# Gated expert rows transposed in 32x32 blocks on VectorE, with wider weight loads and down rows permuted to match

## The chip, the core and the metric

The kernel runs on one core of a Trainium2 chip. Its time is the device time of one execution in microseconds; the lower the better. The engines that matter here are TensorE (PE in the profile; PEld is its weight load), VectorE (DVE), ScalarE (ACT), SyncE (SP), whose queue issues the weight loads, and the 16 DMA engines that carry them from HBM to SBUF.

## The reference, cut to what is computed

The program runs four transformer layers on 256 tokens of width 1024, all in float32. The second layer's feed-forward part is a mixture of eight experts, of which each token uses two:

```python
def moe_swiglu(h, router_w, router_b, w_gate, w_up, w_down):
    logits = h @ router_w + router_b
    top_vals, top_idx = lax.top_k(logits, 2)
    top_w = softmax(top_vals)
    combine = sum(one_hot(top_idx, 8) * top_w[..., None], axis=-2)
    y = 0
    for e in range(8):
        y += combine[..., e:e+1] * ((silu(h @ w_gate[e]) * (h @ w_up[e])) @ w_down[e])
    return y
```

w_gate and w_up of one expert are 1024 x 3584, w_down is 3584 x 1024. That is 44 MB of weights for one expert, and 352 MB for the eight.

## The kernel before

**Order.** The layers follow each other; each engine has its own program, written out by hand, and the engines meet at semaphores. The eight experts run one after another (`moe`, `expert`). For each expert up to 96 tokens are gathered by a product with a 0/1 matrix (`gather`, L1352), so that `ex_hT` holds them as 8 chunks of 128 features by 96 tokens, in three groups of 32 tokens (`GROUPS`, `GROUP`).

**Strips.** A product with 32 tokens as the stationary operand writes 32 partitions of a PSUM bank, and four such products run beside each other, each writing its own 32 (`psum[32 * q:32 * q + 32, ...]`). Such a place is called a strip, and q is its number.

**Gate and up** (`gate_up`, L1397). A job is a pair of a block of 256 hidden columns and a token group; 14 x 3 = 42 jobs go into 11 rounds of four strips, ten whole ones (each strip 256 columns of gate and 256 of up, 512 in all) and one with strips of half the width. So the four strips of a round hold different blocks of columns and different groups. A round's result has tokens on the partitions. ScalarE takes the silu of the gate half (L1843), VectorE multiplies it with the up half into `ex_hb` (L2417).

**Turn** (`turn`, L1412, L764). The down projection needs hidden features on the partitions. TensorE transposes the round's 128x256 tile in two 128x128 transposes into PSUM, and ScalarE copies them into `ex_ff` (L1837, `turned`). The turn of round r - 1 stands in TensorE's program after the products of round r. The last round's turn, one transpose, stands after the first seventh of the down projection.

**Down** (`down`, L1425). Seven parts of four chunks of 128 hidden features; the stationary operand is 128 features by 32 tokens of `ex_ff`, the moving one 512 columns of the down weights. After the fourth part the next expert's tokens are gathered. The result is scaled, and after the first round of the next expert it is scattered back with a second 0/1 product (`scatter`, L1374).

**Weights.** SP issues the loads in order into seven slots of 2 x 1024 KB (four of `ring`, named sb_weights in the profile, three in the arena). An expert takes 21 loads: 14 for gate and up (one load is 512 of the 1024 rows by 512 columns, of gate and of up, in runs of 512 columns, 2 KB), and 7 for down (512 rows each, in runs of 4 KB). Every transfer covers 128 partitions. A load waits for its slot to be free (`claim`), and TensorE frees a slot with the last product that reads it (`LAST_READ`). Before its first product with a load TensorE waits for it (`arrived`).

Of the kernel before, what the change touches and what calls it, by code (L numbers as in the profile page):

```python
# [17 lines left out]
P = 128  # L18
D = 1024
# [91 lines left out]
JOBS = [(bh, g) for bh in range(FFE // GU) for g in range(GROUPS)]  # L111
ROUNDS = -(-len(JOBS) // 4)


def strips_of(r):

    jobs = JOBS[4 * r:4 * r + 4]
    if len(jobs) == 4:
        return [(bh, g, 0, GU) for bh, g in jobs]
    return [(bh, g, lo, P) for lo in (0, P) for bh, g in jobs]  # L120


def gu_slot(bh, k):

    return 2 * (bh // 2) + k // 4


LAST_READ = {}
for _r in range(ROUNDS):
    for _k in range(KC):  # L130
        for _q, (_bh, _, _, _) in enumerate(strips_of(_r)):
            LAST_READ[gu_slot(_bh, _k)] = (_r, _k, _q)
LAST_READ = {at: n for n, at in LAST_READ.items()}

# [50 lines left out]
def program(nc, a, out, stages):  # L185

    ctx = ExitStack()
    with ctx:
# [96 lines left out]
        ex_ff = part(hT_flat, 0, 2, len(JOBS) * GROUP)  # L285
# [133 lines left out]
        hb_turned_e = sem("expert_hb_turned")  # L419
# [131 lines left out]
        moe_down = a["moe_w_down"][0].rearrange("e (k p) n -> e p k n", p=P)  # L551
# [8 lines left out]
        slot_k2048 = [r[:, :, :].rearrange("p k n -> p (k n)").rearrange("p (k n) -> p k n", n=2048) for r in ring]  # L560
        slot_gu = [w.rearrange("p k (h n) -> p k h n", h=2) for w in slot_k1024]

        @block.sync
        def _(sp):
# [52 lines left out]
            def moe(batch):  # L617

                def expert(e):
                    for s in range(21):  # L620
                        j, rank = s % 7, s // 7
                        claim(j, e * 3, rank)
                        if s == SLOTS:

                            sp.wait_ge(x_ready, start_x(1) + TX)
                        if s < 14:
                            u, half = divmod(s, 2)
                            for h, w in enumerate((moe_gate, moe_up)):
                                sp.dma_start(slot_gu[j][:, :, h, :],
                                             w[bass.ds(e, 1), :, 4 * half:4 * half + 4, u * 512:(u + 1) * 512])\  # L630
# [117 lines left out]
        def _(pe):  # L748
# [629 lines left out]
            def moe(batch):  # L1378
# [4 lines left out]
                def expert(first=False, last=False):  # L1383
                    here = set()

                    def arrived(n):
                        if n not in here:
                            here.add(n)
                            pe.wait_ge(landed[n % 7], c.up(landed[n % 7], 32))

                    def gate_up(r):
                        for k in range(KC):
                            for q, (bh, g, lo, w) in enumerate(strips_of(r)):
                                n = gu_slot(bh, k)
                                arrived(n)
                                lo += (bh % 2) * GU
                                mm = pe.matmul(psum[32 * q:32 * q + 32, r % 2, 0:2 * w],  # L1397
                                               ex_hT[:, k, g * GROUP:(g + 1) * GROUP],
                                               slot_gu[n % 7][:, k % 4, :, lo:lo + w], start=(k == 0), stop=(k == KC - 1))
                                if (r, k, q) in LAST_READ:  # L1400
                                    done = freed[LAST_READ[r, k, q] % 7]
                                    if (k, q) == (KC - 1, 3):
                                        owed.append(done)
                                    else:
                                        mm.then_inc(done, 1)
                        mm.then_inc(gu_done_e, 1)

                    def turn(r):
                        pe.wait_ge(hb_done_e, c.up(hb_done_e))
                        if r >= 2:  # L1410
                            pe.wait_ge(ff_ready_e, c.up(ff_ready_e))
                        for h in range(strips_of(r)[0][3] // P):  # L1412
                            tr = transpose(psum[:, 4 + r % 2, h * P:(h + 1) * P], ex_hb[:, r % 2, h * P:(h + 1) * P])
                            if h == 0 and r < ROUNDS - 1:
                                tag(tr)
                        tr.then_inc(hb_turned_e, 1)

                    def down(s):

                        j = (14 + s) % 7  # L1420
                        arrived(14 + s)

                        def part_of(q, bank, k, g, n, start, stop):
                            lo = (GROUPS * (k // 2) + g) * GROUP
                            return pe.matmul(psum[32 * q:32 * q + 32, bank, :], ex_ff[:, k % 2, lo:lo + GROUP],  # L1425
                                             slot_k1024[j][:, k % 4, n * 512:(n + 1) * 512], start=start, stop=stop)
                        for k in range(4 * s, 4 * s + 4):
                            for q in range(4):
                                mm = part_of(q, 2, k, q % 2, q // 2, k == 0, k == 27)
                            if k % 2:  # L1430
                                for q in range(4):
                                    mm = part_of(q, 3, k - 1 + q % 2, 2, q // 2, k == 1, k == 27)
                        if s < 6:
                            mm.then_inc(freed[j], 1)
                        else:
                            mm.then_inc(ex_y_done, 1)
                            owed.append(freed[j])

                    for r in range(ROUNDS):
# [4 lines left out]
                        if r:  # L1444
                            turn(r - 1)
                        if r == 2:
                            if not first:
                                pe.wait_ge(y_added, c.at(y_added))
                            turn_pick()
                    for s in range(7):  # L1450
                        down(s)
                        if s == 0:
                            turn(ROUNDS - 1)
                        if s == 3 and not last:
                            gather()
                        if s == 5:
                            pe.wait_ge(ff_ready_e, c.up(ff_ready_e, 2))
# [5 lines left out]
                if batch:  # L1463
                    with pe.Fori(0, E_) as e:
                        c.begin(e, (picked, 1), (ex_act, 1), (ex_dve, 1), (hb_done_e, ROUNDS), (ff_ready_e, ROUNDS),
                                (ex_y_copied, 1), (pick_wT_ready, 1), (y_added, 1), *[(landed[j], 96) for j in range(7)])
# [66 lines left out]
        def _(act):  # L1533
# [288 lines left out]
            def moe(batch):  # L1822
# [9 lines left out]
                def expert(last=False):  # L1832

                    def turned(r):
                        act.wait_ge(hb_turned_e, c.up(hb_turned_e))
                        w = strips_of(r)[0][3] // 2
                        act.activation(ex_ff[:, :, r * P:r * P + w],  # L1837
                                       psum[:, 4 + r % 2, 0:2 * w].rearrange("p (h t) -> p h t", h=2), ACT.Copy)\
                            .then_inc(ff_ready_e, 1)
                    for r in range(ROUNDS):  # L1840
                        act.wait_ge(gu_done_e, c.up(gu_done_e))
                        w = strips_of(r)[0][3]
                        act.activation(ex_sg[:, r % 2, 0:w], psum[:, r % 2, 0:w], ACT.Silu).then_inc(silu_done_e, 1)  # L1843
                        if r:
                            turned(r - 1)
                    turned(ROUNDS - 1)
# [3 lines left out]
                if batch:  # L1850
                    with act.Fori(0, E_) as e:
                        c.begin(e, (gathered, 1), (gu_done_e, ROUNDS), (hb_turned_e, ROUNDS))
# [50 lines left out]
        def _(dve):  # L1903
# [478 lines left out]
            def moe(batch):  # L2382
# [30 lines left out]
                def expert(e, first=False, last=False):  # L2413
                    for r in range(ROUNDS):
                        w = strips_of(r)[0][3]
                        dve.wait_ge(silu_done_e, c.up(silu_done_e))
                        TT(ex_hb[:, r % 2, 0:w], ex_sg[:, r % 2, 0:w], psum[:, r % 2, w:2 * w], ALU.mult).then_inc(hb_done_e, 1)  # L2417
                        if r == 0 and not first:
# [16 lines left out]
                if batch:  # L2435
                    with dve.Fori(0, E_) as e:
                        c.begin(e, (moe_link, 1), (gathered, 1), (pick_turned, 1), (silu_done_e, ROUNDS), (scattered, 2),
# [110 lines left out]
```

## Time and profile before

| | |
|---|---|
| median of 3 runs | 3033.21 us (3028.47 to 3035.98) |
| the profiled execution's own time | 3029.22 us |
| its span, first to last instruction | 3027.4 us |
| TensorE busy | 2889.6 us, 95% |
| the eight experts | from about 590 to 1574 us of the span |
| granted clock of TensorE, mean | 0.967 |

The span is cut into stretches by time. A granted clock of 1.00 is TensorE's 2.4 GHz, 0.5 its other level, 1.2 GHz. "DMA share" is the mean busy share of the 16 DMA engines; their packets overlap a little, so that it can be over 1.

### The profile page before, as it was taken

To read this page: it belongs to the slowest core of one execution; us is meant where nothing else is said; L and a number is where in the kernel's file an instruction comes from. 1 tells how busy PE (TensorE), PEld (TensorE's weight loads), DVE (VectorE), ACT (ScalarE), POOL (GpSimd) and SP (SyncE) were. 2 spreads that over 40 slices of the span, in tenths; PEclk is the share of its full clock that TensorE was granted. 3 is DMA by queue.
4 is the path that set the end of the run, shared out by engine and by line. 5 is a ranking of instruction groups with operands and counts; after the bars stand their busy time and mean duration, and the time that the engine had idled before them with its cause. 6 is when DMAs were issued, how large, how long until landed. Compare 5 with 4: busy or idle time off the path is not lost.

```text
span 3027.4 us, 39471 instructions
## 1 busy us (share of the span) xinstructions
PE 2889.6 (95%) x17906; PEld 1386.6 (46%) x17906; DVE 608.1 (20%) x1540; ACT 464.1 (15%) x997; POOL 3.8 (0%) x22
## 2 busy tenths in 40 slices
PE   6899989899999999999999997899999999978999
PEld 4457636433333333333334446444444444455784
DVE  2510016300010010100112228410000033354000
ACT  1110010200000010000013433210000023422000
POOL 0000000000000000000000000000000000000000
PEclk9999999799999999999999997899999999988999
DMA  8867685499999999999971120034342231121442
GB/s 301 318 222 251 247 315 215 169 348 345 392 344 353 389 343 391 348 349 387 341 269 56 56 70 17 1 111 165 113 167 104 104 108 56 56 84 57 139 150 72
DMA packets 290506, 630.03 MB, mean 208 GB/s; under 512 B 12153, under 2 KB 93421, under 8 KB 277918
## 3 DMA queue, kind: packets, MB, share of 16 engines
q1 hardware_dynamic: 290222, 627.29, 56.0%
q8 instruction: 142, 2.33, 0.3%
q0 software_dynamic: 112, 0.17, 0.0%
q14 instruction: 30, 0.25, 0.0%
HBM read 626.37 MB, written 1.05 MB: 207 GB/s over the span
## 4 chain that ended last, share of the span: by engine, by line
PE 91%; DVE 4%; DMA 1%; ACT 1%; issue 1%; SPq 1%; POOL 0%; POOLq 0%; DVEq 0%; ACTq 0%
PE banks L1397 19%; PE banks L1266 17%; PE banks L1029 10%; PE banks L1425 10%; PE banks L1306 10%; PE banks L764 3%; PE banks L960 3%; PE banks L1242 3%; PE banks L782 2%; PE banks L834 2%; PE banks L922 2%; PE banks L1085 1%; PE banks L845 1%; PE banks L1352 1%; PE banks L1374 1%; DVE sb_gate_bc L2245 1%
## 5 line engine op out<-in xcount | busy, mean ns | idle before, releaser
L1266 PE MATMUL banks<-sb_hT,sb_weights 128*128 128x256 f32 (+1 forms) x1792 | 529.9, 456 | 0.0
L1266 PEld LDWEIGHTS banks<-sb_hT,sb_weights 128*128 128x128 f32 x1792 | 338.6, 190 | 191.6 <-issue 162.7
L1397 PE MATMUL banks<-sb_weights,sb_arena 128*32 128x512 f32 x3072 | 369.6, 594 | 1.6 <-ACT sb_arena L1827 1.6
L1029 PE MATMUL banks<-sb_weights,sb_hT 128*128 128x512 f32 x736 | 323.6, 596 | 7.3 <-ACT sb_arena L1660 7.3
L1306 PE MATMUL banks<-sb_weights,sb_arena 128*128 128x512 f32 x704 | 305.7, 594 | 1.1 <-DMA sb_weights<-ffn_w_down 1.1
L1397 PE MATMUL banks<-sb_arena 128*32 128x512 f32 (+1 forms) x2560 | 285.8, 551 | 0.0
L1029 PEld LDWEIGHTS banks<-sb_weights,sb_hT 128*128 128x128 f32 x736 | 139.1, 191 | 172.9 <-issue 164.4
L1306 PEld LDWEIGHTS banks<-sb_weights,sb_arena 128*128 128x128 f32 x704 | 132.6, 190 | 169.1 <-issue 167.1
L1397 PEld LDWEIGHTS banks<-sb_weights,sb_arena 128*32 128x32 f32 x3072 | 102.3, 110 | 213.4 <-issue 211.7
L1425 PE MATMUL banks<-sb_weights,sb_hT 128*32 128x512 f32 x1536 | 168.1, 593 | 0.0
L1397 PEld LDWEIGHTS banks<-sb_arena 128*32 128x32 f32 x2560 | 85.7, 110 | 150.4 <-issue 140.7
L2417 DVE TENSOR_TENSOR sb_arena<-sb_arena,banks 128x256 f32<-128x256 f32 (+1 forms) x88 | 36.0, 409 | 559.3 <-ACT sb_arena L1843 559.3
L2317 DVE TENSOR_TENSOR sb_arena<-sb_arena,banks 128x256 f32<-128x256 f32 (+1 forms) x56 | 28.9, 517 | 550.3 <-ACT sb_arena L1789 550.3
L1843 ACT ACTIVATE sb_arena<-banks 128x256 f32<-128x256 f32 (+1 forms) x88 | 33.0, 375 | 682.2 <-PE banks L1397 682.2
L1425 PE MATMUL banks<-sb_arena,sb_hT 128*32 128x512 f32 x1152 | 125.2, 593 | 0.0
L782 PE MATMUL banks<-sb_weights,sb_cond 128*32 128x512 f32 x768 | 93.9, 616 | 14.2 <-DMA sb_weights<-ada_w 14.2
L1789 ACT ACTIVATE sb_arena<-banks 128x256 f32<-128x256 f32 (+1 forms) x56 | 25.8, 461 | 528.1 <-PE banks L1266 528.1
L1425 PEld LDWEIGHTS banks<-sb_weights,sb_hT 128*32 128x32 f32 x1536 | 48.3, 110 | 107.6 <-issue 106.7
L960 PE MATMUL banks<-sb_weights,sb_mixT 128*128 128x512 f32 x192 | 88.7, 622 | 1.4 <-ACT sb_mixT L1723 1.4
L764 PEld LDWEIGHTS banks<-sb_ident,sb_arena 128*128 128x128 f32 (+2 forms) x358 | 43.3, 157 | 88.2 <-issue 78.0
L1242 PE MATMUL banks<-sb_weights,sb_hT 128*128 128x512 f32 x192 | 83.4, 592 | 0.0
L764 PE MATMUL banks<-sb_ident,sb_arena 128*128 128x128 f32 (+2 forms) x358 | 72.6, 312 | 9.0 <-DMA sb_arena<-conv_w 5.0
(257 smaller groups left out, 2120.0 us busy)
## 6 DMA issues: line engine op xcount, KB each, us to landing
sb_weights<-moe_w_gate SPq DMA_DIRECT2D x64, 1024.0 KB, 9.6
sb_weights<-moe_w_up SPq DMA_DIRECT2D x64, 1024.0 KB, 11.9
sb_weights<-moe_w_down SPq DMA_DIRECT2D x64, 1024.0 KB, 9.1
sb_weights<-ada_w SPq DMA_DIRECT2D x48, 1024.0 KB, 9.3
sb_weights<-w_mod SPq DMA_DIRECT2D x48, 1024.0 KB, 8.7
sb_arena<-moe_w_gate SPq DMA_DIRECT2D x48, 1024.0 KB, 7.0
sb_arena<-moe_w_up SPq DMA_DIRECT2D x48, 1024.0 KB, 9.2
sb_arena<-moe_w_down SPq DMA_DIRECT2D x48, 1024.0 KB, 10.1
```

Of the source, the lines that this page charges most:

```text
L764: return pe.transpose(dst, src, ident[0:n, 0:n])
L782: mm = pe.matmul(psum[32 * q:32 * q + 32, bank, :], cond[:, k, :], slot_k2048[j][:, kk, q * 512:(q + 1) * 512], start=(k == 0), stop=(k == ...
L834: mm = pe.matmul(place(ch), ring[j][:, k, ch * P:(ch + 1) * P], hT[:, k, 0:T * P], start=(k == 0), stop=(k == KC - 1))
L922: mm = pe.matmul(psum[:, out_bank(L, n, t), :], mixT[:, k, t * P:(t + 1) * P], ring[w[n]][:, k, :], start=(k == 0), stop=(k == 4))
L960: mm = pe.matmul(psum[:, out_bank(L, n, t), :], mixT[:, k, t * P:(t + 1) * P], ring[j[n]][:, k, :], start=(k == 0), stop=(k == KC - 1))
L1029: mm = pe.matmul(dst, hT[:, k, t * P:(t + 1) * P], ring[j][:, k, :], start=(k == 0), stop=(k == KC - 1))
L1242: mm = pe.matmul(psum[:, n, :], hT[:, k, t * P:(t + 1) * P], ring[js[b]][:, k, :], start=(k == 0), stop=(k == KC - 1))
L1266: mm = pe.matmul(dst, ring[j][:, k, lo:lo + P], hT[:, k, 0:T * P], start=(k == 0), stop=(k == KC - 1))
L1306: mm = pe.matmul(psum[:, bank, :], ffT[:, 8 * kb + k, t * P:(t + 1) * P], ring[j][:, k, :], start=(kb == 0 and k == 0), stop=(kb == 2 and ...
L1397: mm = pe.matmul(psum[32 * q:32 * q + 32, r % 2, 0:2 * w], ex_hT[:, k, g * GROUP:(g + 1) * GROUP], slot_gu[n % 7][:, k % 4, :, lo:lo + w], ...
L1425: return pe.matmul(psum[32 * q:32 * q + 32, bank, :], ex_ff[:, k % 2, lo:lo + GROUP], slot_k1024[j][:, k % 4, n * 512:(n + 1) * 512], star ...
L2417: TT(ex_hb[:, r % 2, 0:w], ex_sg[:, r % 2, 0:w], psum[:, r % 2, w:2 * w], ALU.mult).then_inc(hb_done_e, 1)
```

## The change

Four things are changed together, all in the experts.

- **Rounds.** A round is now one token group by 1024 hidden columns: strip q takes columns 256 q to 256 q + 255 of the unit, for gate and up. Units 0 to 2 have 1024 columns, three rounds each (one for each group), unit 3 has 512 columns and three rounds of half the width: 12 rounds, `round_of(r)`.
- **Transposes.** TensorE's `turn` and ScalarE's copy are gone. VectorE transposes the product tile in 32x32 blocks straight from `ex_hb` into `ex_ff`. Such a transpose stays within 32 partitions, so strip q's columns end up on partitions 32 q to 32 q + 31.
- **Weights of gate and up.** The first 12 loads are 256 rows by 1024 columns, in runs of 4 KB; the two loads of unit 3 stay as they were.
- **Weights of down.** The rows must lie where the transposed features lie: feature 256 q + 32 i + c of a unit on partition 32 q + c in chunk i. Each of the seven loads is now four transfers, one for each strip, to 32 partitions each (512 KB).

TensorE waits for `hb_done_e` of the round two before ahead of each round from the third on, for nine `ff_ready_e` ahead of the down projection and for the last three ahead of its seventh part. VectorE waits for its own last transpose ahead of each product, and for the product ahead of the transpose. The four loads of a unit are freed in the third of its rounds, one after two chunks each.

```diff
+ROUNDS = 12
+def round_of(r):
+    return (r // GROUPS, r % GROUPS, GU) if r < 9 else (3, r - 9, P)
+def gu_load(s, k):
+    return 4 * s + k // 2 if s < 3 else 12 + k // 4
+def ff_at(kc, g):
+    s, i = divmod(kc, 8)
+    return 256 * (GROUPS * s + g) + GROUP * i if s < 3 else 2304 + P * g + GROUP * i
...
-        ex_ff = part(hT_flat, 0, 2, len(JOBS) * GROUP)
+        ex_ff = part(hT_flat, 0, 28 * GROUPS * GROUP)
...
-        moe_down = a["moe_w_down"][0].rearrange("e (k p) n -> e p k n", p=P)
+        moe_down_sets = [a["moe_w_down"][0][:, D * u:min(D * u + D, FFE), :].rearrange("e (q i c) n -> e q c i n", q=4, c=GROUP)
+                         for u in range(4)]
...
-                        if s < 14:
-                            u, half = divmod(s, 2)
+                        if s < 12:
+                            u, quarter = divmod(s, 4)
+                            for h, w in enumerate((moe_gate, moe_up)):
+                                sp.dma_start(slot_wide[j][:, :, h, :],
+                                             w[bass.ds(e, 1), :, 2 * quarter:2 * quarter + 2, u * D:(u + 1) * D])\
+                                    .then_inc(landed_of(L)[j], 16)
+                        elif s < 14:
...
-                            lo = 4 * (s - 14)
-                            for h in range(2):
-                                sp.dma_start(slot_k1024[j][:, 2 * h:2 * h + 2, :],
-                                             moe_down[bass.ds(e, 1), :, lo + 2 * h:lo + 2 * h + 2, :])\
-                                    .then_inc(landed_of(L)[j], 16)
+                            u, half = divmod(s - 14, 2)
+                            for q in range(4):
+                                rows = moe_down_sets[u][bass.ds(e, 1), q, :, 4 * half:4 * half + 4, :]
+                                sp.dma_start(slot_k1024[j][32 * q:32 * q + 32, :, :], rows).then_inc(landed_of(L)[j], 16)
...
                     def gate_up(r):
+                        u, g, w = round_of(r)
+                        if r >= 2:
+                            pe.wait_ge(hb_done_e, c.up(hb_done_e))
                         for k in range(KC):
+                            n = gu_load(u, k)
+                            arrived(n)
+                            for q in range(4):
+                                cols = slice(w * q, w * (q + 1))
+                                wts = slot_wide[n % 7][:, k % 2, :, cols] if u < 3 else slot_gu[n % 7][:, k % 4, :, cols]
                                 mm = pe.matmul(psum[32 * q:32 * q + 32, r % 2, 0:2 * w],
+                                               ex_hT[:, k, g * GROUP:(g + 1) * GROUP], wts,
+                                               start=(k == 0), stop=(k == KC - 1))
...
-                        if r:
-                            turn(r - 1)
...
+                    pe.wait_ge(ff_ready_e, c.up(ff_ready_e, ROUNDS - 3))
                     for s in range(7):
+                        if s == 6:
+                            pe.wait_ge(ff_ready_e, c.up(ff_ready_e, 3))
                         down(s)
                         if s == 0:
-                            turn(ROUNDS - 1)
+                            pe.wait_ge(hb_done_e, c.up(hb_done_e, 2))
...
                         dve.wait_ge(silu_done_e, c.up(silu_done_e))
+                        dve.wait_ge(ff_ready_e, c.at(ff_ready_e))
                         TT(ex_hb[:, r % 2, 0:w], ex_sg[:, r % 2, 0:w], psum[:, r % 2, w:2 * w], ALU.mult).then_inc(hb_done_e, 1)
+                        dve.wait_ge(hb_done_e, c.up(hb_done_e))
+                        lo = ff_at(8 * u, g)
+                        dve.transpose(ex_ff[:, lo:lo + w], ex_hb[:, r % 2, 0:w]).then_inc(ff_ready_e, 1)
```

## Rows read from the trace of the kernel before

**Rows 1.** The page: its head and the busy time of each engine.

```profile
span 3027.4 us, 39471 instructions
PE 2889.6 (95%) x17906; PEld 1386.6 (46%) x17906; DVE 608.1 (20%) x1540; ACT 464.1 (15%) x997; POOL 3.8 (0%) x22
```

**Rows 2.** Table of stretches: one expert, all eight. Columns as in its first line.

```profile
core 0: us, PE busy (x) PEld busy (x) DVE busy (x) ACT busy (x) POOL busy (x), PEclk, DMA share, GB/s
...
835.00:957.00 122.00, 122.00 (x1120) 40.24 (x1115) 11.41 (x28) 9.16 (x26) 0.00 (x0) 1.00 0.97 363
...
590.00:1574.00 984.00, 979.63 (x8938) 327.36 (x8939) 95.54 (x244) 83.07 (x224) 0.00 (x0) 1.00 0.95 357
```

**Rows 3.** Chain of waits in order of time, first expert (start us, us, what).

```profile
600.68 13.94 PE banks L1397 x128
...
659.66 7.00 PE banks L1397 x64
666.67 0.37 PE banks L764 x2
667.04 7.00 PE banks L1397 x64
674.04 0.37 PE banks L764 x2
674.41 3.59 PE banks L1397 x64
...
683.66 0.26 PE banks L764
...
718.82 6.92 PE banks L1397 x62
...
840.57 6.92 PE banks L1397 x62
```

**Rows 4.** Waits in one expert, 835 to 957 us (total us, times, longest).

```profile
ACT sb_arena L1843 <- PE banks L1397: 88.3, 11, 21.1
DVE sb_arena L2417 <- ACT sb_arena L1843: 69.8, 11, 7.4
```

**Rows 5.** Waits of SP's load queue in the same stretch.

```profile
SPq L629 <- PE banks L1397: 34.6, 6, 13.1
SPq L629 <- PE banks L1425: 29.5, 6, 7.8
SPq L635 <- PE banks L1397: 24.2, 4, 10.2
```

**Rows 6.** Table of stretches by what the loads carry; columns as in rows 2.

```profile
560.00:590.00 30.00, 18.71 (x72) 12.87 (x70) 13.47 (x45) 7.58 (x17) 2.30 (x3) 0.69 0.83 289
600.00:610.00 10.00, 9.32 (x88) 2.89 (x92) 0.82 (x3) 2.30 (x4) 0.00 (x0) 1.00 0.07 24
...
620.00:633.00 13.00, 13.00 (x120) 4.14 (x116) 1.44 (x3) 1.45 (x4) 0.00 (x0) 1.00 1.05 387
662.00:676.00 14.00, 14.00 (x144) 4.61 (x140) 0.84 (x2) 1.45 (x4) 0.00 (x0) 1.00 1.03 411
850.00:858.00 8.00, 8.00 (x70) 2.17 (x66) 1.90 (x2) 0.00 (x0) 0.00 (x0) 1.00 0.26 80
5.00:12.00 7.00, 2.04 (x12) 0.68 (x16) 0.00 (x0) 0.00 (x0) 0.00 (x0) 1.00 1.01 425
17.50:23.50 6.00, 1.02 (x8) 0.00 (x0) 1.83 (x4) 4.06 (x7) 0.00 (x0) 0.87 1.01 354
```

**Rows 7.** DMA view, 17.5 to 23.5 us: packets by size.

```profile
DMA packets 341, 2.13 MB, mean 354 GB/s; under 512 B 30, under 2 KB 93, under 8 KB 93
```

**Rows 8.** Groups of instructions by line and shape, 835 to 957 us.

```profile
L2417 DVE TENSOR_TENSOR sb_arena<-sb_arena,banks 128x256 f32<-128x256 f32 x10 | 4.2, 421 | 66.3 <-ACT sb_arena L1843 66.3
L1837 ACT ACTIVATE sb_hT<-banks 128x256 f32<-128x256 f32 x10 | 3.9, 385 | 0.1
...
L2456 DVE TENSOR_TENSOR sb_x<-sb_x,banks 128x1024 f32<-128x1024 f32 x2 | 2.4, 1221 | 1.5 <-PE banks L1374 1.5
...
L2417 DVE TENSOR_TENSOR sb_arena<-sb_arena,banks 128x128 f32<-128x128 f32 x1 | 0.3, 289 | 3.4 <-ACT sb_arena L1843 3.4
```

**Rows 9.** SP's queue in order of time: issues (start us, us).

```profile
9.62 4.54 SPq L569 DMA_DIRECT2D sb_arena<-conv_w  x2
...
611.22 0.37 SPq L629 DMA_DIRECT2D sb_weights<-moe_w_gate  x1
611.63 0.51 SPq L629 DMA_DIRECT2D sb_weights<-moe_w_up  x1
```

**Rows 10.** TensorE in order of time: end of the last down projection.

```profile
1551.59 15.63 PE L1425 MATMUL banks<-sb_arena,sb_hT 128*32 128x512 f32 x144
```

More of the change, by code:

```diff
@@ L110 @@
 BATCHES = -(-SEQ // CAP)
[L111 to L133, printed above, removed]
+ROUNDS = 12
[6 more added lines that the diff above has]
+    return 256 * (GROUPS * s + g) + GROUP * i if s < 3 else 2304 + P * g + GROUP * i
 def shape_constants():
@@ L560, in program @@
         slot_k2048 = [r[:, :, :].rearrange("p k n -> p (k n)").rearrange("p (k n) -> p k n", n=2048) for r in ring]
+        slot_wide = [w.rearrange("p k n -> p (k n)").rearrange("p (k h n) -> p k h n", h=2, n=D) for w in slot_k1024]
         slot_gu = [w.rearrange("p k (h n) -> p k h n", h=2) for w in slot_k1024]
@@ L625, in expert @@
                             sp.wait_ge(x_ready, start_x(1) + TX)
-                        if s < 14:
-                            u, half = divmod(s, 2)
+                        if s < 12:
[5 more added lines that the diff above has]
+                        elif s < 14:
+                            half = s - 12
                             for h, w in enumerate((moe_gate, moe_up)):
                                 sp.dma_start(slot_gu[j][:, :, h, :],
-                                             w[bass.ds(e, 1), :, 4 * half:4 * half + 4, u * 512:(u + 1) * 512])\
+                                             w[bass.ds(e, 1), :, 4 * half:4 * half + 4, 3 * D:FFE])\
                                     .then_inc(landed_of(L)[j], 16)
                         else:
-                            lo = 4 * (s - 14)
-                            for h in range(2):
-                                sp.dma_start(slot_k1024[j][:, 2 * h:2 * h + 2, :],
-                                             moe_down[bass.ds(e, 1), :, lo + 2 * h:lo + 2 * h + 2, :])\
-                                    .then_inc(landed_of(L)[j], 16)
+                            u, half = divmod(s - 14, 2)
+                            for q in range(4):
+                                rows = moe_down_sets[u][bass.ds(e, 1), q, :, 4 * half:4 * half + 4, :]
+                                sp.dma_start(slot_k1024[j][32 * q:32 * q + 32, :, :], rows).then_inc(landed_of(L)[j], 16)
                 if batch:
@@ L1388, in arrived @@
                             here.add(n)
-                            pe.wait_ge(landed[n % 7], c.up(landed[n % 7], 32))
+                            pe.wait_ge(landed[n % 7], c.up(landed[n % 7], 32 if n < 14 else 64))
                     def gate_up(r):
+                        u, g, w = round_of(r)
+                        if r >= 2:
+                            pe.wait_ge(hb_done_e, c.up(hb_done_e))
                         for k in range(KC):
[L1393 to L1396, printed above, removed]
-                                mm = pe.matmul(psum[32 * q:32 * q + 32, r % 2, 0:2 * w],
[L1398 to L1405, printed above, removed]
@@ L1406, in gate_up @@
-                        mm.then_inc(gu_done_e, 1)
[L1408 to L1416, printed above, removed]
+                            n = gu_load(u, k)
@@ L1418, in down @@
+                            if g == GROUPS - 1:
+                                if k == KC - 1:
+                                    owed.append(freed[n % 7])
+                                elif gu_load(u, k + 1) != n:
+                                    mm.then_inc(freed[n % 7], 1)
+                        mm.then_inc(gu_done_e, 1)
                     def down(s):
@@ L1429, in down @@
                                 mm = part_of(q, 2, k, q % 2, q // 2, k == 0, k == 27)
+                                if k == q == 0:
+                                    tag(mm)
                             if k % 2:
@@ L1465, in moe @@
                         c.begin(e, (picked, 1), (ex_act, 1), (ex_dve, 1), (hb_done_e, ROUNDS), (ff_ready_e, ROUNDS),
-                                (ex_y_copied, 1), (pick_wT_ready, 1), (y_added, 1), *[(landed[j], 96) for j in range(7)])
+                                (ex_y_copied, 1), (pick_wT_ready, 1), (y_added, 1), *[(landed[j], 128) for j in range(7)])
                         expert()
@@ L1832, in expert @@
                 def expert(last=False):
[L1834 to L1839, printed above, removed]
                     for r in range(ROUNDS):
                         act.wait_ge(gu_done_e, c.up(gu_done_e))
-                        w = strips_of(r)[0][3]
+                        w = round_of(r)[2]
                         act.activation(ex_sg[:, r % 2, 0:w], psum[:, r % 2, 0:w], ACT.Silu).then_inc(silu_done_e, 1)
-                        if r:
-                            turned(r - 1)
-                    turned(ROUNDS - 1)
                     if not last:
@@ L1851, in moe @@
                     with act.Fori(0, E_) as e:
-                        c.begin(e, (gathered, 1), (gu_done_e, ROUNDS), (hb_turned_e, ROUNDS))
+                        c.begin(e, (gathered, 1), (gu_done_e, ROUNDS))
                         expert()
@@ L2436, in moe @@
                     with dve.Fori(0, E_) as e:
-                        c.begin(e, (moe_link, 1), (gathered, 1), (pick_turned, 1), (silu_done_e, ROUNDS), (scattered, 2),
+                        c.begin(e, (moe_link, 1), (gathered, 1), (pick_turned, 1), (silu_done_e, ROUNDS), (hb_done_e, ROUNDS), (ff_ready_e, ROUNDS), (scattered, 2),
                                 (y_added, 1), (ex_y_done, 1))
```

12 lines of the change are left out of this document (6 added, 6 removed).

## Prediction

> **What bounds the kernel now.** I read the head of the page first: TensorE is busy 95% of the span [rows 1]. The change touches only the eight experts, so the next view is the table of stretches: in one expert (835 to 957 us) TensorE is busy for the whole stretch at full clock, and the DMA engines are busy too, 0.97 at 363 GB/s [rows 2]. Two resources are near their ends at once, and the question for this change is which of them an expert waits for. The chain of waits answers for the kernel as it is: it runs through TensorE alone, 7.00 us of a round, 0.37 us of transposes, the next round, down to the down projection [rows 3]. One expert begins at 718.82, the next at 840.57 (the first round after each down projection), so an expert costs 121.75 us. No wait of a compute engine for a load stands among the waits of that stretch; the largest are ScalarE for TensorE and VectorE for ScalarE [rows 4]. The load queue on SP waits the other way round, for TensorE to free slots: 88.3 us in its three largest rows [rows 5].
>
> How far the loads are from being the bound comes from stretches with one kind of load in flight. Runs of 2 KB (gate and up) move at 387 GB/s with the engines' share at 1.05, runs of 4 KB (down) at 411 with 1.03; in the hole at 850 to 858 us, with every slot full, 80 GB/s move [rows 6]. A load is 2 x 1024 KB = 2.097 MB and an expert has 21: 14 of gate and up, 29.36 MB, 75.9 us at 387; 7 of down, 14.68 MB, 35.7 us at 411. Together 111.6 us of loading inside 121.75 us. The reader should see that the loads have 10 us of slack per expert and no more: slower loads take over the end long before anything else does.
>
> **TensorE's part.** The change removes 21 transposes per expert and their waits. With a turn in between, rounds start 7.375 us apart (7.00 + 0.37); the first two, with none in between, took 13.94 us, 6.97 each [rows 3]. Ten turns therefore give 10 x 0.40 = 4.0 us, the single transpose in the down projection 0.26 us [rows 3]. The matrix work stays: 10 rounds of 512 columns and one of 256 become 9 and 3, and half a round took 3.59 us [rows 3], so two halves for one whole cost 7.18 - 7.00 = 0.2 us. Net -4.1 us; if the drain at a round's end goes as well, 10 x (7.00 - 6.97) more, 0.3 us. I take -4.3 us per expert, -34 us for eight. So TensorE alone would need 117.4 us per expert.
>
> **ScalarE and VectorE.** ScalarE loses 11 copies of 385 ns [rows 8], which nothing waited long for: gain nothing. VectorE gains 12 block transposes. The trace has none; the nearest row is the product of the same 128x256 tile, 421 ns [rows 8]. Bounds: 289 ns, the 128x128 product, and 1.22 us, the dearest VectorE operation of this stage, a 128x1024 sum [rows 8]. I take 0.42. VectorE then does product and transpose, 0.84 us, after 0.385 of ScalarE, 1.2 us a round. New on TensorE: from the third round on it waits for the product of the round two before. That was ready more than a whole round earlier, even among half rounds of 3.59 us, and the first down load waits for the ninth round's transpose, which ends while three half rounds run. New on VectorE: it waits for its own last transpose before the next product and for the product before the transpose; queued behind are the sum of the scattered rows, the copy of the turned picks and the next expert's pick columns, each of which has a round or more to go. Cost nothing; the cover is the 69.8 us that VectorE waits for ScalarE [rows 4], and at the upper bound, 12 x 0.8 = 10 us more per expert, the cover still holds.
>
> **SP.** Down loads go from 14 issues to 28 per expert, and each new one still passes the same slot claims in order. One issue takes 0.37 to 0.51 us [rows 9], so 14 x 0.44 = 6 us of SP's time, inside its 88 us of waits [rows 5]. Slots are now freed in bursts: the four loads of a unit all in the third of its rounds, 1.7 us apart. Three slots are left to load ahead, 15.3 us at 411 GB/s, against two rounds, 13.9 us: about even, so the hole of 8 us becomes shorter, not longer. Nothing.
>
> **The loads themselves** decide. Twelve of the 14 gate and up loads get 4 KB runs, priced at 411 instead of 387: 25.17 MB in 61.2 us, the last two 10.8 us, 72.0 instead of 75.9. The down loads keep 4 KB runs, but each is now four transfers, each to 32 partitions, where every large load in the trace covers 128. No row shows a large load to a quarter of the partitions. Bound below: the engines set the rate, whatever the partitions, and 14.68 MB take 35.7 us at 411. Bound above: a partition takes no more than it does now, 411 / 4 = 103 GB/s, 142.5 us. The nearest row is far away: the two loads of conv_w to 31 partitions, 31 rows of 1.5 KB each, 95 KB in all, which pass among large loads between 17.5 and 23.5 us (93 - 30 = 63 packets of 512 B to 2 KB [rows 7], 62 of them its rows of 1.5 KB). There 354 GB/s move, between 5 and 12 us 425, at a share of 1.01 both times [rows 6]; 71 GB/s for 6 us are 426 KB lost for 95 KB carried, so these bytes cost 5.5 times their size. SP's issue of the two took 4.54 us [rows 9], where that of a large load takes 0.37 to 0.51: the queue was pushing back. The row lies on the slow side, but with short runs and few bytes, so I do not take it whole: I take the middle of the two bounds in ratio, the root of 411 x 103, 206 GB/s, half the present rate. The down loads then take 71.3 us.
>
> The Trainium skill weighs in here, "SBUF — State Buffer", section on the DMA port swizzle: partitions 0 to 31 reach 8 of 16 ports, 189 GB/s measured at 1 MiB, 218 as the limit, and two transfers on different halves issued together gain 6%, so the four quarters would not make each other good. Read by the row alone (share 1.03, engines the limit) the sum is 2995; by the page's figures it would be an estimate of 3162 (218) to 3245 (189). No run here shows it yet.
>
> **Sum.** An expert's loads: 72.0 + 71.3 = 143.3 us, above the 117.4 of TensorE, so the loads set the end. Seven loads are in before the first round starts at 600.68 [rows 3] (600 to 610 us moves 24 GB/s, the slots being full [rows 6]). The first slot comes free in the third round, at 600.7 + 13.9 + 1.7 = 616.3. From there: five wide loads 25.5, two of 2 KB 10.8, down 71.3, then 7 x 143.3 = 1003.1: the last load lands at 1727. The last seventh of a down projection takes 5.2 us, end at 1732. Before, the last down projection ended at 1551.59 + 15.63 = 1567.2 [rows 10]. That is +165 us, and nothing after the experts changes. The profiled execution took 3029.22 us (span 3027.4), 4 us under the median of the runs, 3033.21, and inside their range. 3029 + 165 = 3194 us.
>
> **Rivals.**
> 1. The partitions don't matter (faster). Loads of 72.0 + 35.7 = 107.7 us hide under 117.4 of TensorE, and the 34 us come out: 2995 us. For it: the share of 1.03 says that the engines are the limit, and each could carry its sixteenth of any transfer. Against it: the conv_w row. It decides from a down rate of 14.68 / (117.4 - 72.0) = 323 GB/s up. 0.19.
> 2. A rate between 295 and 323 GB/s: loads and TensorE meet near 121.75, no change, 3029 us. The 16 engines needn't be in step, so quarters may overlap partly. 0.04.
> 3. The quarter rate: 72.0 + 142.5 = 214.5 us an expert, 8 x 71.2 = 570 us above the sum, 3764 us. Conv_w's row speaks for it, but it has 1.5 KB rows. 0.03.
> 4. VectorE's transposes take the place of the loads as bound. They would need over 2.4 us each beside a half round of 3.59 us (3.59 - 0.385 - 0.42 - 0.39); at 3 us, three half rounds grow by 0.6 us, 8 x 1.8 = 14 us on rival 1, 3009 us. Nothing in VectorE's rows comes near. 0.01.
>
> My forecast, half rate, gets 0.73. Within it the down rate could be 185 to 265 GB/s: 14.68 MB in 79.4 or 55.4 us, +65 or -127 us. A further cost on its high side: TensorE would work 5.2 of 10.2 us in the down projection, and where it had gaps before, its granted clock was lower: 0.69 on average from 560 to 590 us with 18.7 of 30 us busy [rows 6], a mix of the 1.2 and 2.4 GHz levels. At 1.2 a down load takes 10.3 us, still beside its load of 10.2; the gather and the first round afterwards would not be hidden whole, 2 us an expert, 16 us. Its own range is 3070 to 3265.
>
> **Numbers.** 0.3% is about 9 us, what a measurement of this kernel can tell from no change. Slower: 0.73 + 0.03 = 0.76. Same: 0.04. Faster: 0.19 and the 0.01 of rival 4. As one in five lies on the faster side, the range has to reach 2995: 2985 to 3260, leaving out the quarter rate and the slow tail.
>
> **What would show it.** An expert's stretch near 143 us instead of 121.75; in the down projection, waits of TensorE for the down loads, some 5 us a load; the GB/s falling to about 200 where down loads are in flight, with the engines' share still near 1; 411 instead of 387 in gate and up. Rounds back to back without L764 between them would show TensorE's part right even so. The forecast is wrong if down loads still move above 323 GB/s, and its size is wrong if the rate is between.

## The result

The changed kernel takes 3232.05 us (median of 4 runs, 3221.94 to 3236.18) against 3033.18 us before: a ratio of 1.0652, 95% interval 1.0628 to 1.0676, 199 us slower. The forecast was 3194 us, slower, in a range of 2985 to 3260. Its profiled execution took 3233.7 us, 204.5 us more than that of before.

The head of the changed kernel's page, to be read beside [rows 1]:

```profile
span 3231.9 us, 40350 instructions
PE 2927.3 (91%) x18250; PEld 1403.0 (43%) x18250; DVE 648.1 (20%) x1644; ACT 435.9 (13%) x917; POOL 3.8 (0%) x22
```

TensorE is no longer busy nearly all the time. The table of stretches for one expert (columns as in [rows 2]) shows why; the stretches are cut by what the loads do:

```profile
748.20:895.90 147.70, 126.08 (x1158) 41.97 (x1158) 16.44 (x41) 5.67 (x16) 0.00 (x0) 0.94 1.00 298
748.20:761.50 13.30, 13.25 (x88) 4.06 (x92) 3.31 (x4) 0.38 (x1) 0.00 (x0) 0.85 1.01 401
761.50:766.50 5.00, 5.00 (x52) 1.55 (x48) 0.87 (x2) 0.38 (x1) 0.00 (x0) 1.00 0.20 57
766.50:784.00 17.50, 17.50 (x168) 5.40 (x162) 2.31 (x5) 0.77 (x2) 0.00 (x0) 1.00 1.02 410
784.00:795.00 11.00, 11.00 (x108) 3.25 (x100) 3.04 (x12) 0.77 (x2) 0.00 (x0) 1.00 0.98 366
796.00:802.00 6.00, 6.00 (x64) 1.82 (x56) 0.86 (x2) 0.38 (x1) 0.00 (x0) 1.00 1.05 386
806.00:871.00 65.00, 52.89 (x544) 20.48 (x540) 3.90 (x13) 2.61 (x8) 0.00 (x0) 0.93 1.03 215
877.00:896.00 19.00, 11.25 (x94) 2.85 (x90) 1.29 (x2) 0.00 (x0) 0.00 (x0) 0.90 1.03 409
```

The last two columns tell it. Gate and up in 4 KB runs move at 409 to 410 GB/s, the two 2 KB loads at 386, as they did before [rows 6]. From 806 to 871 us only down loads are in flight: the engines' share stays at 1.03, as in the 411 GB/s of before, and 215 GB/s come through. A share that stays while the rate halves means that each packet takes about twice as long: 16 engines x 1.03 x 4096 B / 215 GB/s = 314 ns instead of 164 at 411. An expert costs 147.7 us instead of 121.75.

TensorE now waits for loads, of which [rows 4] had none. The largest of its waits for loads in the same stretch (total us, times, longest):

```profile
PEld banks L1403 <- DMA sb_weights<-moe_w_up: 10.2, 3, 3.7
PEld banks L1422 <- DMA sb_weights<-moe_w_down: 8.5, 2, 5.0
PE banks L1422 <- DMA sb_arena<-moe_w_down: 7.1, 3, 4.5
PE banks L1422 <- DMA sb_weights<-moe_w_down: 6.7, 2, 4.1
PEld banks L1422 <- DMA sb_arena<-moe_w_down: 6.4, 2, 5.4
```

TensorE in order of time, in the last down projection: one seventh starts every 9.6 to 9.9 us. Where it runs at full clock its work is 5.36 us. It answers to [rows 10]:

```profile
1721.42 7.05 PE L1422 MATMUL banks<-sb_weights,sb_hT 128*32 128x512 f32 x48 [4.11 <-DMA sb_weights<-moe_w_down]
1731.11 7.05 PE L1422 MATMUL banks<-sb_weights,sb_hT 128*32 128x512 f32 x48 [2.63 <-DMA sb_weights<-moe_w_down]
1740.96 7.05 PE L1422 MATMUL banks<-sb_arena,sb_hT 128*32 128x512 f32 x48 [2.79 <-DMA sb_arena<-moe_w_down]
1750.82 5.36 PE L1422 MATMUL banks<-sb_arena,sb_hT 128*32 128x512 f32 x48 [2.81 <-DMA sb_arena<-moe_w_down]
1760.46 8.06 PE L1422 MATMUL banks<-sb_arena,sb_hT 128*32 128x512 f32 x48 [4.28 <-DMA sb_arena<-moe_w_down]
```

VectorE's block transposes stand among the groups by line and shape (count, busy us, mean ns, idle us before them):

```profile
L2410 DVE STREAM_TRANSPOSE sb_hT<-sb_arena 128x256 f32<-128x256 f32 x72 | 32.1, 445 | 2.5
L2410 DVE STREAM_TRANSPOSE sb_hT<-sb_arena 128x128 f32<-128x128 f32 x24 | 7.5, 311 | 0.8
```

And the chain of waits of the first expert no longer has a transpose of the products in it; the rounds follow each other at 6.90 us (36.23 us for 5.25 rounds of 64) up to the point where the loads take over:

```profile
600.46 20.81 PE banks L1403 x192
621.27 0.59 PE banks L766 x4
621.86 36.23 PE banks L1403 x336
658.10 0.31 SPq L639
```

The step from TensorE to SPq L639, the issue of the quarter transfers, is where the path moves from the products to the loads.

### The profile page after: what moved, and what is told of

Its sections match the earlier page's. It is cut to its first block, busy times and chain, and to the rows that moved or that the text cites. A ratio compares the mean times of both kernels' runs of the same rounds, so it can differ in the third digit from the quotient of the medians.

```text
span 3231.9 us, 40350 instructions
## 1 busy us (share of the span) xinstructions
PE 2927.3 (91%) x18250; PEld 1403.0 (43%) x18250; DVE 648.1 (20%) x1644; ACT 435.9 (13%) x917; POOL 3.8 (0%) x22
## 4 chain that ended last, share of the span: by engine, by line
PE 70%; SPq 17%; DMA 6%; DVE 4%; ACT 1%; issue 1%; POOL 0%; POOLq 0%; DVEq 0%; ACTq 0%
PE banks L1268 16%; PE banks L1403 13%; SPq L639 10%; PE banks L1031 10%; PE banks L1308 9%; SPq L626 6%; DMA sb_weights<-moe_w_up 4%; PE banks L962 3%; PE banks L1244 3%; PE banks L784 2%; PE banks L836 2%; PE banks L766 2%; PE banks L924 1%; PE banks L1087 1%; PE banks L847 1%
## 5 line engine op out<-in xcount | busy, mean ns | idle before, releaser
L1403 PE MATMUL banks<-sb_weights,sb_arena 128*32 128x512 f32 x3072 | 363.0, 620 | 52.4 <-DMA sb_weights<-moe_w_up 50.9
L1403 PE MATMUL banks<-sb_arena 128*32 128x256 f32 (+1 forms) x3072 | 256.8, 486 | 0.0
L1422 PE MATMUL banks<-sb_weights,sb_hT 128*32 128x512 f32 x1536 | 193.8, 661 | 51.8 <-DMA sb_weights<-moe_w_down 51.8
L1422 PE MATMUL banks<-sb_arena,sb_hT 128*32 128x512 f32 x1152 | 152.4, 685 | 60.2 <-DMA sb_arena<-moe_w_down 60.2
L1403 PEld LDWEIGHTS banks<-sb_arena 128*32 128x32 f32 x3072 | 99.4, 110 | 147.6 <-issue 116.2
L1422 PEld LDWEIGHTS banks<-sb_arena,sb_hT 128*32 128x32 f32 x1152 | 41.4, 123 | 165.8 <-issue 118.6
L836 PE MATMUL banks<-sb_hT,sb_weights 128*128 128x256 f32 x288 | 67.9, 400 | 5.5 <-ACT sb_hT L1587 5.5
## 6 DMA issues: line engine op xcount, KB each, us to landing
sb_arena<-moe_w_gate SPq DMA_DIRECT2D x48, 1024.0 KB, 13.9
```

Of the source, the lines that this page charges most:

```text
L836: mm = pe.matmul(place(ch), ring[j][:, k, ch * P:(ch + 1) * P], hT[:, k, 0:T * P], start=(k == 0), stop=(k == KC - 1))
L1403: mm = pe.matmul(psum[32 * q:32 * q + 32, r % 2, 0:2 * w], ex_hT[:, k, g * GROUP:(g + 1) * GROUP], wts, start=(k == 0), stop=(k == KC - 1))
```

## Experiments

### e1: the same change with down loads to all partitions

A strip need not take 256 columns in a row. If strip q takes the q-th 32 columns of every 128, a block transpose puts feature 128 i + 32 q + c on partition 32 q + c of chunk i, which is the old place of that row. Then the down loads stay as they were.

```diff
-                                cols = slice(w * q, w * (q + 1))
-                                wts = slot_wide[n % 7][:, k % 2, :, cols] if u < 3 else slot_gu[n % 7][:, k % 4, :, cols]
+                                wts = slot_wide[n % 7][:, k % 2, :, :] if u < 3 else slot_gu[n % 7][:, k % 4, :, :]
+                                wts = wts.rearrange("p h (i q c) -> p h i q c", q=4, c=GROUP)[:, :, :, q, :]
...
-                            for q in range(4):
-                                rows = moe_down_sets[u][bass.ds(e, 1), q, :, 4 * half:4 * half + 4, :]
-                                sp.dma_start(slot_k1024[j][32 * q:32 * q + 32, :, :], rows).then_inc(landed_of(L)[j], 16)
+                            lo = 4 * (s - 14)
+                            for h in range(2):
+                                sp.dma_start(slot_k1024[j][:, 2 * h:2 * h + 2, :],
+                                             moe_down[bass.ds(e, 1), :, lo + 2 * h:lo + 2 * h + 2, :])\
+                                    .then_inc(landed_of(L)[j], 16)
...
```

> The changed kernel, but strip q of a round takes every fourth block of 32 columns, so that the down rows lie as before and a down load is again two transfers to 128 partitions. Theory (the quarter transfers alone made the change slow): packets of 4 KB take 159 ns again instead of 318, an expert falls from 147.7 us to TensorE's own 117 us, the time to about 2995 us (0.985 to 0.992 of the kernel before). Rival (the transposes on VectorE, the new waits or the bursts of freed slots cost too): an expert of over 120 us, 3020 us or more. Rival (reading the moving operand in blocks of 32 columns is slower): rounds over 7.0 us with no wait for loads.

Measured: 2992.77 us, ratio 0.9865 (0.9849 to 0.9882). The chain of waits of one of its experts:

```profile
723.55 3.63 PE banks L1376 x16
727.19 13.87 PE banks L1403 x128
741.06 0.59 PE banks L766 x4
741.64 51.70 PE banks L1403 x576
793.34 20.60 PE banks L1422 x192
813.94 3.74 PE banks L1354 x32
817.68 15.57 PE banks L1422 x142
833.26 6.92 PE banks L1403 x62
840.17 3.63 PE banks L1376 x16
```

TensorE alone again, 840.17 - 723.55 = 116.62 us an expert. So the rest of the change gives 5.1 us an expert, and the loss goes away with the quarter transfers. Both rivals fall: with the loads hidden, VectorE's transposes, the new waits and the bursts of freed slots cost nothing, and reading blocks of 32 columns costs nothing (six whole rounds and three halves in 51.70 us, 6.9 a round). What the bursts cost once the loads set the time is the question of e6.

### e2, e3, e4: the kernel before with its down loads cut by partitions

Here only the loads change; rounds, turns and the order of rows in HBM are those of before. Each of the three `for` lines belongs to one run.

```diff
-                            for h in range(2):
-                                sp.dma_start(slot_k1024[j][:, 2 * h:2 * h + 2, :],
-                                             moe_down[bass.ds(e, 1), :, lo + 2 * h:lo + 2 * h + 2, :])\
+                            for p0, p1 in [(0, 32), (32, 64), (64, 96), (96, 128)]:      # e2
+                            for p0, p1 in [(0, 64), (64, 128)]:                          # e3
+                            for p0, p1 in [(32, 96), (0, 32), (96, 128)]:                # e4
+                                sp.dma_start(slot_k1024[j][p0:p1, :, :], moe_down[bass.ds(e, 1), p0:p1, lo:lo + 4, :])\
                                     .then_inc(landed_of(L)[j], 16)
...
```

> The kernel before with one change: each down load is four transfers to 32 partitions each, rows in their old order. Theory: the down loads fall to about 215 GB/s, an expert needs 75.9 + 68.3 = 144.2 us of loading and some idle time for slots, the time is 3200 to 3240 us. Rival (the permuted order of the down rows in HBM made them slow, not the partitions): no change, 3033 us.

> The kernel before with each down load as two transfers to 64 partitions each, 0 to 63 and 64 to 127. Theory A (which partitions: 0 to 63 lie behind the same half of the ports as 0 to 31): as slow as the quarters, 215 GB/s, 3200 to 3240 us. Theory B (the rate goes with the number of partitions): a quarter gave half the rate, so a half gives all of it, 411 GB/s, 3033 us.

> The kernel before with each down load as three transfers: partitions 32 to 95, 0 to 31, 96 to 127. Theory A (which partitions: 32 to 95 take one half of the ports from 32 to 63 and the other from 64 to 95): half of the down bytes at 411 GB/s and half at 215, 17.9 + 34.1 = 52 us, an expert of 128 to 134 us, 3080 to 3130 us. Theory B (number of partitions): the middle at 411 as in the halves, the quarters at 215, the same 52 us, but then the halves must have come out at 3033. Rival (any transfer to fewer than 128 partitions has half the rate): as the quarters, 3200 to 3240 us.

Measured: e2 3237.63 us (1.0672, 1.0654 to 1.0690), e3 3237.05 (1.0671, 1.0653 to 1.0689), e4 3208.51 (1.0570, 1.0547 to 1.0594). A stretch with down loads alone, of e2, e3 and e4 in that order (last columns: share, GB/s):

```profile
810.00:870.00 60.00, 47.11 (x409) 16.27 (x405) 2.27 (x7) 3.27 (x10) 0.00 (x0) 0.91 1.03 219
```

```profile
810.00:865.00 55.00, 43.12 (x373) 15.11 (x365) 1.95 (x6) 3.06 (x9) 0.00 (x0) 0.91 1.03 220
```

```profile
810.00:855.00 45.00, 35.92 (x323) 12.88 (x311) 1.52 (x5) 2.33 (x7) 0.00 (x0) 0.92 1.03 230
```

e2 alone makes the kernel before as slow as the change did, so the permuted order of rows in HBM is not the cause. Nor is the number or the size of the transfers: e3 has two of 1 MB a load, as before, and is as slow as e2. With that theory B falls: 64 partitions, 0 to 63, are as slow as 32. e4 came out between: both of its theories missed, by some 80 us, and its time lies where the rival had it. Its rate is between the two as well: 230 GB/s are far from the 282 that half the bytes at 411 would give (14.68 MB in 52 us), and close to the rival's 215. The packet records of its trace say the same: of the 2514 packets of 4 KB that start between 810 and 855 us, none takes under 200 ns. But e4 could not tell a transfer to 32 to 95 that is slow by itself from one that is held up by its neighbours in the queue, which is why the next three were made.

### e7, e8, e9: one transfer a load, nothing beside it

Each leaves out half of the down rows, so that these runs count for their traces alone. Each `+` line belongs to one run and takes the place of the two transfers of before.

```diff
...
+                            sp.dma_start(slot_k1024[j][32:96, 0:4, :], moe_down[bass.ds(e, 1), 32:96, lo:lo + 4, :])   # e7
+                            sp.dma_start(slot_k1024[j][0:64, 0:4, :], moe_down[bass.ds(e, 1), 0:64, lo:lo + 4, :])     # e8
+                            sp.dma_start(slot_k1024[j][:, 0:2, :], moe_down[bass.ds(e, 1), :, lo:lo + 2, :])           # e9
...
```

> The kernel before with each down load cut to one transfer of 1 MB, to partitions 32 to 95; the other half of the down rows is left out (old contents of the slot are read). Nothing but this transfer is in flight in the down projection, so the engines can't be out of step with other down transfers. Theory A (ports: this half reaches both sides): 4 KB packets of 159 ns, the DMA engines' share in the down projection near a half. Rival (any transfer to fewer than 128 partitions runs at half the rate): packets near 318 ns, share near 1.

> The same with the one transfer to partitions 0 to 63; the other half of the down rows is left out. Theory A and the rival both expect packets near 318 ns and a share near 1; with packets of 159 ns both fall, and the half rate comes from transfers queued behind each other.

> The same amount, 1 MB a load, to all 128 partitions (two of the four chunks; the other two are left out). Every theory expects packets of 159 ns and a share near a half in the down projection: the yardstick for the other two.

The pages' list of DMA issues (KB each, median us from issue to landing), e7, e8, e9:

```profile
sb_weights<-moe_w_down SPq DMA_DIRECT2D x32, 1024.0 KB, 5.5
```

```profile
sb_weights<-moe_w_down SPq DMA_DIRECT2D x32, 1024.0 KB, 12.0
```

```profile
sb_weights<-moe_w_down SPq DMA_DIRECT2D x32, 1024.0 KB, 4.9
```

And the same stretch of the three, with down loads alone:

```profile
784.00:796.00 12.00, 12.00 (x114) 3.61 (x110) 0.42 (x1) 0.72 (x2) 0.00 (x0) 1.00 0.81 266
```

```profile
784.00:796.00 12.00, 12.00 (x114) 3.59 (x110) 0.42 (x1) 0.72 (x2) 0.00 (x0) 1.00 1.03 208
```

```profile
784.00:796.00 12.00, 12.00 (x114) 3.61 (x110) 0.79 (x2) 0.96 (x3) 0.00 (x0) 1.00 0.76 270
```

The same 1 MB to 64 partitions: to 32 to 95 it lands in 5.5 us, near the 4.9 of all 128; to 0 to 63 in 12.0. In e8 the engines are busy all the time, 1.03 at 208 GB/s; in e7 0.81 at 266, which includes time without a load. The GB/s in 40 slices of the same 12 us, e7, e8, e9:

```profile
GB/s 191 82 82 177 341 355 410 410 423 355 423 355 27 0 137 328 96 137 314 396 437 437 423 410 341 41 137 123 205 246 218 246 382 410 478 410 382 232 27 0
```

```profile
GB/s 218 205 218 219 219 191 205 205 205 218 205 218 191 218 218 205 191 205 218 205 191 219 205 218 218 218 218 205 191 191 205 205 205 205 205 205 205 219 205 218
```

```profile
GB/s 273 96 109 164 55 300 369 396 437 423 423 410 300 14 41 177 164 300 287 437 423 423 423 437 355 27 0 96 137 82 437 410 423 437 423 410 396 287 14 0
```

Between its pauses e7 reaches 410 and more, as e9 does; e8 stays between 191 and 219. By the packet records of the traces the median 4 KB packet of the down loads takes 159 ns in e7 and in e9, and 327 in e8. So the rival falls, that any transfer to fewer than 128 partitions has half the rate, and so does a half rate that needs several transfers in the queue.

The share near a half that was expected for e7 and e9 in the down projection could not be seen: the stretch from 784 to 796 us lies in the rounds ahead of the down projection, which is where the down loads are in flight, and from 807 us on SP issues the next expert's gate and up. The three take 3027.70, 3026.99 and 3031.70 us (one run each), as the kernel before: half the down bytes are hidden even at the half rate (75.9 + 7.34 MB / 208 GB/s = 35.3, 111 us).

So it matters which partitions a transfer covers, and not only how many. That 0 to 63 lie behind one half of what takes the data in, and 32 to 95 behind both, fits e3, e7 and e8, but the runs show rates and not ports. Open is e4: alone, the transfer to 32 to 95 is fast; between quarters it is not. That its neighbours hold it up follows from the two together; how they do is not shown.

The Trainium skill, "SBUF — State Buffer", the DMA port swizzle, has it so: partitions 0 to 31 and 0 to 63 reach the same 8 of 16 ports, about 218 GB/s as the limit, and the others come with partition 64. The runs agree: 215 to 220 GB/s in quarters and halves, and nearly the full rate for 32 to 95, which lie on both sides of 64.

### e5: neighbours in the queue on different sides

```diff
-                            for q in range(4):
+                            for q in (0, 2, 1, 3):
                                 rows = moe_down_sets[u][bass.ds(e, 1), q, :, 4 * half:4 * half + 4, :]
```

> The changed kernel with the four quarters of a load issued in the order 0, 2, 1, 3 instead of 0, 1, 2, 3, so that neighbours in the queue lie on different sides (0 to 63, 64 to 127). Theory (the engines go through the queue nearly in step, so at any time they all write one side): no change, 215 GB/s in the down projection, 3232 us. Rival (engines run ahead of each other by a microsecond or two, more than the 1.3 us that a quarter takes an engine, and the two sides overlap): over 240 GB/s, 3200 us or less.

Measured: 3197.26 us, ratio 1.0549 (1.0532 to 1.0567). Down loads alone:

```profile
810.00:860.00 50.00, 41.88 (x452) 16.99 (x448) 3.02 (x10) 2.23 (x7) 0.00 (x0) 0.97 1.04 230
```

Neither side had it right. 230 GB/s is more than no change: 14.68 MB in 63.8 us instead of 68.3, 8 x 4.5 = 36 us, near the 31 to 35 us that the time fell by (by the ratios, each against the kernel before on its own chip, 0.0103 x 3033; by the medians 3232 - 3197). It is less than the 240 of the rival. The order matters a little; that the two sides then overlap, because the engines drift apart in the queue, is an argument, since no view shows a single engine. The rival's 1.3 us for a quarter belongs to packets of 159 ns; at the 314 of the change it takes an engine 2.5 us (128 packets over 16 engines).

The Trainium skill, "SBUF — State Buffer", on two transfers for the two halves ("Can I just issue two DMAs to hit both halves?"), gives 6% for the pair over a single one. The nearest pair here agrees: e3's two halves against e8's single one, 220 to 208 GB/s, 6%. The order of the quarters, 230 to 215, 7%, is another comparison.

### e6: the scatter out of the first unit

```diff
-                        if r == 0 and not first:
+                        if r == 6 and not first:
                             scatter()
...
-                        if r == 2:
+                        if r == 8:
                             ...
                             turn_pick()
```

(and on VectorE the sums from round 0 to 6, the copy of the picks from 3 to 9, the next picks from 5 to 11)

> The changed kernel with the scatter of the last expert's rows moved from behind round 0 to behind round 6 (with it the turned picks from round 2 to 8, their copy from 3 to 9, the next pick from 5 to 11). Theory (the changed kernel's experts take 147.7 us and not 140.3 because the DMA engines stand idle some 4.5 us with all slots full: three loads ahead, 15.3 us, against two rounds, the scatter of 3.7 us and the first quarter of the third round): the hole at the start of an expert shrinks by about 3.7 us, seven experts, about 26 us, 3205 us. Rival (TensorE's clock or the waits in the down projection make the difference): no change, 3232 us.

Measured: 3210.49 us, ratio 1.0583 (1.0565 to 1.0601), beside 1.0652 of the change: 0.0069 x 3033 = 21 us of the expected 26 (with both intervals, 12 to 30). The stretches where the change has its hole (57 GB/s) are full:

```profile
757.00:762.00 5.00, 5.00 (x52) 1.47 (x48) 0.63 (x2) 0.38 (x1) 0.00 (x0) 1.00 1.03 406
762.00:767.00 5.00, 5.00 (x52) 1.52 (x48) 0.24 (x1) 0.00 (x0) 0.00 (x0) 1.00 1.03 406
```

### e10: e1 once more

The kernel of e1, measured again beside e6.

> The version with down loads to all partitions once more, on the same chip as the one above: about 2993 us, 0.985 to 0.988 of the kernel before.

Measured: 2995.46 us, 0.9879 (0.9863 to 0.9896). It beats both kernels, the one before by 1.2 to 1.4%, in two separate measurements on the same chip.

## Why the prediction was right, and where its sizes were off

**What bounds.** Right. The 10 us of slack in the loads was the number that decided: an expert whose loads need more than 121.75 us is set by them, and TensorE's gain is then invisible.

**The loads.** The mechanism was right and the price nearly: half the rate, 206 GB/s forecast, 215 measured, 71.3 against 68.3 us. But 206 was only the middle of two bounds in ratio, and that it came so close is luck. The conv_w row was no evidence for it: by the trace's packet records its 62 packets of 1.5 KB start one after the other, from 17.45 to 22.66 us, with a median of 82 ns each, so they passed in single file while the large loads beside them went on. Their cost can come from passing one at a time, and the row does not speak for a slow quarter. What the rows did not hold is the reason, which e3 and e7 show: which partitions, not how many. The upper bound, a quarter of the rate, fell with the 215 GB/s of the change itself. The gate and up term, 411 for 387 GB/s, was right: 409 to 410.

**SP.** This is the step that failed in size. "About even, so the hole of 8 us becomes shorter, not longer. Nothing" set three loads ahead, 15.3 us, against two rounds, 13.9 us. Between those rounds stands the scatter, 3.63 us in e1's chain, and the first load of the unit is freed only a quarter into the third round. The engines' hole is 5.0 us in the stretch at 761.5, at 57 GB/s, 4.3 us lost, and 1.2 us more at 784 to 795 (366 GB/s). So the loads' sum is 61.4 (25.17 MB at 410) + 10.9 + 68.3 = 140.6 us, and with the two holes 146.1 of the 147.7 us measured; 1.6 us are not accounted for. In the kernel before a hole cost nothing, since TensorE set the end; once the loads set it, each idle microsecond of theirs counts. e6 shows it: without this hole about 21 us are gone.

**TensorE.** -4.3 us forecast, -5.1 measured in e1 (121.75 - 116.62), for the most part because back to back a half round costs 3.44 us (51.70 - 6 x 6.90 = 10.3 for three), not 3.59, and a whole one 6.90, not 6.97. Rival 1's 2995 us is what e1 takes, 2993.

**ScalarE and VectorE.** Right, and hidden: a transpose takes 445 ns (forecast 420), a half one 311.

**SP's issues** were rightly priced at nothing, though the chain runs through them: an issue of a quarter there lasts about 2.1 us, one of a half in e3 4.5, close to what the transfer itself takes (2.4 and 4.8 us at 215 to 220 GB/s), and e3 is as slow with half as many of them. So they wait for the DMA queue, not the other way round. **The clock** in the down projection fell to 0.93 and after it to 0.90, as the text allowed for; e1, whose TensorE has no waits for loads, keeps 1.00 from 715 to 835 us. What the lower clock costs was not tried.

**The sum.** +165 us forecast for the profiled execution, 204.5 measured. The last down projection ends at 1768.3 instead of the forecast 1732, 36 us of the 40 missing: about 7 x (147.7 - 143.3) = 31 us of it is the holes less the better rate. Another 4.6 us lie between the last down projection and the next layer, where 10.9 us pass (1768.3 to 1779.2) instead of 6.3 (1567.2 to 1573.5). "Nothing after the experts changes" was wrong by that much, and not because of the loads: e1 has the same 11 us (1529.0 to 1540.0). TensorE stands idle for 3.47 us of it in the changed kernel and 3.64 in e1, against 0.68 before, and the profile names nothing that it waits for; the cause stays open. Some 4 us are left over.

## What to carry to other kernels

Before a load is split by partitions, take its GB/s at a full engine share and ask what half of that does to the slack: here 10 us of slack per expert met 68.3 - 35.7 = 32.6 us more of loading. A layout forced by one engine (blocks of 32 on VectorE) can often be met by the order in which another engine reads (strips of every fourth block) instead of by the loads. And when the bound moves to the loads, holes that were free before must be priced anew.

## What the runs showed of the hardware

- A transfer to partitions 0 to 63 runs at 208 GB/s, one of the same size to 32 to 95 lands in 5.5 us, near one to all 128 (4.9 us), against 12.0. Queued between transfers to quarters, the one to 32 to 95 loses this: 230 GB/s for the mix.
- Four quarters queued one behind the other run at 215 to 219 GB/s with the engines' share at 1.03: a full share is no sign of a full rate.
- A moving operand read in blocks of 32 columns of 128 costs TensorE nothing: rounds of 6.9 us either way.
- A 128x256 transpose in 32x32 blocks takes VectorE 445 ns in float32, 24 ns more than a product of that size.
